# A streaming-encoder trunk: four k transposes and four k-k products each in one block, and the outer decays as two column tiles

### What does this kernel compute?

```python
kc = to_chunks(k, n)                                  # l2-normalised k
gc = jnp.cumsum(to_chunks(g, n), axis=-1)
decay = jnp.exp(jnp.where(causal, gc[..., :, None] - gc[..., None, :], -jnp.inf))
lower = jnp.where(strict, jnp.einsum('bnhid,bnhjd->bnhij', k_beta, kc) * decay, 0.0)
a_mat = jnp.eye(CHUNK) + lower
sol = lax.linalg.triangular_solve(a_mat, rhs, left_side=True, lower=True, unit_diagonal=True)
```

### What was edited?

`ktr` 0 to 3 all stand at step 8 (before: two at step 8, two at step 9), in banks 6, 7, 4 and 5. `kk` 0 to 3 all stand at step 10 (before: two at 10, two at 11), in banks 7, 4, 6 and 5. SyncE's wait for the four `kk`, with the copies of the diagonal blocks behind it, and the copy back move one load earlier, from j = 12 and 13 to j = 11 and 12. Each `off` product of 128x512 becomes two of 128x256 that fill the two column halves of the array, and its readers on ScalarE become four of 64x256 instead of two of 64x512.

```diff
-    s[8] = [("ktr", 0), ("ktr", 1), ("conv", 5), ("silu", 4)]
-    s[9] = [("ktr", 2), ("ktr", 3), ("knorm",), ("conv", 6), ("silu", 5)]
-    s[10] = [("conv", 7), ("silu", 6), ("kk", 0), ("kk", 1)]
-    s[11] = [("evac", 8), ("evac", 9), ("evac", 10), ("evac", 11), ("silu", 7), ("kk", 2), ("kk", 3), ("conv", 8)]
+    s[8] = [("ktr", t) for t in range(TT)] + [("conv", 5), ("silu", 4)]
+    s[9] = [("knorm",), ("conv", 6), ("silu", 5)]
+    s[10] = [("conv", 7), ("silu", 6)] + [("kk", t) for t in range(TT)]
+    s[11] = [("evac", 8), ("evac", 9), ("evac", 10), ("evac", 11), ("silu", 7), ("conv", 8)]
...
     if k == "ktr":
-        return ((6, 7, 4, 6)[x],)
+        return ((6, 7, 4, 5)[x],)
     if k == "kk":
-        return ((7, 4, 6, 7)[x],)
+        return ((7, 4, 6, 5)[x],)
...
                     load(L, CHUNK_M + j, CHUNK_M + j, 512 if j + 3 in HALVES else 1024)
-                    if j == 12:
+                    if j == 11:
                         for t in range(TT):
                             b = banks_of(("kk", t))[0]
                             sp.wait_ge(misc_out[b].h, misc_out[b].at(L, USE[("kk", t), b] + 1))
...
-                    elif j == 13:
+                    elif j == 12:
                         sp.wait_ge(dg_out.h, dg_out.at(L, 128))
                         sp.dma_start(tri[:, :, :], dg_home.rearrange("n c i j -> (n c) i j")).then_inc(tri_in.h, 16)
...
                     elif k == "off":
-                        i = step[1]
+                        i, n = step[1], SEQ // 2
                         use(L, step, 4 + i)
                         pe.wait_ge(gs01_done.h, gs01_done.at(L, 1))
-                        done(pe.matmul(bank(4 + i, 0, SEQ, 0, CH), con[:, K_STRICT:K_STRICT + CH], Cs01[:, 8 * i:8 * i + 8, :],
-                                       start=True, stop=True), 4 + i)
+                        for a in range(2):
+                            last = pe.matmul(bank(4 + i, n * a, n, CH * a, CH * a + CH), con[:, K_STRICT:K_STRICT + CH],
+                                             Cs01[:, 8 * i + 4 * a:8 * i + 4 * a + 4, :], start=True, stop=True)
+                        done(last, 4 + i)
...
-                        src = bank(4 + i, 0, SEQ, 0, CH).rearrange("p (a c) -> p a c", c=CH)
-                        act.activation(NN[0:CH, 8 * i:8 * i + 8, CH:P], src, ACT.Exp)
-                        act.activation(attnT[0:CH, 8 * i:8 * i + 8, CH:P], src, ACT.Exp).then_inc(misc_out[4 + i].h, 1)
+                        for dst in (NN, attnT):
+                            for a in range(2):
+                                src = bank(4 + i, 256 * a, 256, CH * a, CH * a + CH).rearrange("p (a c) -> p a c", c=CH)
+                                last = act.activation(dst[0:CH, 8 * i + 4 * a:8 * i + 4 * a + 4, CH:P], src, ACT.Exp)
+                        last.then_inc(misc_out[4 + i].h, 1)
```

### What did one profiled run look like?

One profiled execution on the slowest core, in us unless ns is written; L12 is line 12 of the kernel. 1 busy time (PEld: TensorE's weight loads), 2 busy tenths in 40 slices (PEclk: granted clock), 3 DMA queues, 4 the chain that ended last, 5 costly groups with the idle time before them and its releaser, 6 DMA issues.

```text
span 2264.3 us, 29327 instructions
## 1 busy us (share of the span) xinstructions
PE 2231.6 (99%) x11496; PEld 1866.5 (82%) x11496; DVE 1006.5 (44%) x1424; ACT 826.3 (36%) x1459; POOL 76.1 (3%) x106
## 2 busy tenths in 40 slices
PE   7999999999999999999999999999999999999998
PEld 7888888778888888888888888887788888888887
DVE  4434324694436443442253433247834365343423
ACT  5323224544533532231252322256445335232211
POOL 0000001001000100000000000010000001000000
PEclk9999999999999999999999999999999999999999
DMA  4232322321123332322233223232211233323222
GB/s 163 93 102 93 101 94 85 121 75 59 55 84 98 126 109 96 101 94 95 83 111 99 96 94 101 93 101 96 83 57 57 84 132 102 102 93 102 93 97 80
DMA packets 67705, 215.15 MB, mean 95 GB/s; under 512 B 15248, under 2 KB 16016, under 8 KB 66832
## 3 DMA queue, kind: packets, MB, share of 16 engines
q1 hardware_dynamic: 65584, 201.10, 27.1%
q0 software_dynamic: 2016, 12.58, 1.5%
HBM read 206.84 MB, written 6.82 MB: 94 GB/s over the span
## 4 chain that ended last, share of the span: by engine, by line
PE 91%; DVE 4%; ACT 2%; DMA 2%; issue 1%; SPq 0%; POOL 0%; DVEq 0%; ACTq 0%
PE ps L505 20%; PE ps L506 20%; PE ps L507 20%; PE ps L554 8%; PE ps L552 8%; PE ps L553 8%; DMA raw<-in_wstream_dram 1%; DVE tmp L1446 1%; PE ps L714 1%; PE ps L517 1%; PE ps L775 1%; DVE wlo L1262 1%; ACT uhi L947 0%; ACT tmp L938 0%; PE ps L796 0%
## 5 line engine op out<-in xcount | busy, mean ns | idle before, releaser
L1262 DVE TENSOR_TENSOR wlo<-raw,whi 128x1024 fp32r<-128x1024 f32 (+1 forms) x376 | 457.4, 1217 | 914.8 <-ACT whi L897 904.6
L505 PE MATMUL ps<-uhi,whi 128*128 128x512 f32 (+1 forms) x2208 | 830.3, 376 | 3.0 <-DVE wlo L1262 1.6
L506 PE MATMUL ps<-ulo,whi 128*128 128x512 f32 (+1 forms) x2208 | 820.6, 372 | 0.0
L507 PE MATMUL ps<-uhi,wlo 128*128 128x512 f32 (+1 forms) x2208 | 820.6, 372 | 0.0
L897 ACT ACTIVATE whi<-raw 128x1024 fp32r<-128x1024 f32 (+1 forms) x372 | 390.3, 1049 | 942.8 <-PE ps L507 551.6
L505 PEld LDWEIGHTS ps<-uhi,whi 128*128 128x128 f32 x2208 | 418.1, 189 | 78.8 <-issue 6.0
L507 PEld LDWEIGHTS ps<-uhi,wlo 128*128 128x128 f32 x2208 | 417.6, 189 | 72.2
L506 PEld LDWEIGHTS ps<-ulo,whi 128*128 128x128 f32 x2208 | 418.0, 189 | 70.6 <-issue 1.0
L552 PE MATMUL ps<-whi,hhi 128*128 128x512 f32 x704 | 274.4, 390 | 0.0
L554 PE MATMUL ps<-whi,hlo 128*128 128x512 f32 x704 | 274.0, 389 | 0.0
L553 PE MATMUL ps<-wlo,hhi 128*128 128x512 f32 x704 | 273.9, 389 | 0.0
(11 more groups left out here) (218 smaller groups left out, 1590.5 us busy)
## 6 DMA issues: line engine op xcount, KB each, us to landing
raw<-in_wstream_dram SPq DMA_DIRECT2D x368, 512.0 KB, 3.4
x_home<-x POOLq DMA_DIRECT2D x4, 1024.0 KB, 4.4
x<-x_home POOLq DMA_DIRECT2D x2, 2048.0 KB, 8.9
gain<-in_gp_dram POOLq DMA_DIRECT2D x6, 512.0 KB, 6.7
x<-in_x_dram SPq DMA_DIRECT2D x4, 512.0 KB, 8.1
raw<-in_wstream_dram SPq DMA_DIRECT2D x8, 256.0 KB, 2.8
out_dram<-x SPq DMA_DIRECT2D x8, 256.0 KB, 2.1
rcs<-in_rope_dram POOLq DMA_DIRECT2D x2, 512.0 KB, 3.9
```

The costliest lines, as they stand in the source:

```text
L505: pe.matmul(o, lh, bhi, start=first, stop=False)
L506: pe.matmul(o, lh, blo, start=False, stop=False)
L507: return pe.matmul(o, ll, bhi, start=False, stop=last)
L1262: dve.tensor_tensor(wlo[:, s, 0:cols], raw[:, s % RAWS, 0:cols], whi[:, s, 0:cols].bitcast(f32), ALU.subtract) \
```

### How fast was the old version?

| what | value |
|---|---|
| time, median of 3 runs | 2266.73 us (2265.84 to 2267.16) |
| the profiled execution's own time | 2266.13 us |
| its span | 2264.3 us |
| granted TensorE clock | 0.997 |
| busy: TensorE matmul / VectorE / ScalarE | 99% / 44% / 36% of the span |
| the chain that ended last | TensorE 91%, VectorE 4%, ScalarE 2%, DMA 2% |
| median from issue to landing, weight chunk of 512 KB / of 256 KB | 3.4 / 2.8 us |
| TensorE's waits for VectorE's step at L1562 (rope), both layers | 8.0 us |

### What did the forecast say?

VectorE's arrival at the rope products was taken to set the time, with TensorE waiting there. Per layer, 3.1 us more stall less 0.9 us gained made 2.2 us, 4.4 us in both layers: 2271.0 us, range 2265.5 to 2274.5 us.

### What happened to the run time?

Change in run time: +0.28%.

The changed kernel takes 2272.52 us (median of 8 runs, 2271.34 to 2273.49) against 2266.74 us (8 runs): 5.78 us more, a ratio of 1.0028 with a 95% interval of 1.0017 to 1.0039. It is a slowdown, small but clear.

The account below looks back on a forecast made before the run.

Parts of the forecast that it names:

- That VectorE, not TensorE, sets the time up to the rope products: Between chunks 8 and 17 of each mixer: TensorE waits 2.69 + 1.11 us at the ropes, so its savings only lengthen this.
- The earlier start of VectorE: At the first transposes: they come 0.9 us earlier, so VectorE's run of work starts at about 446.7 instead of 447.60.
- The stall: VectorE's wait for chunk 15: grows from 1.11 to some 4.2 us, 3.1 us more per layer.
- The time at which VectorE wanted the chunk: At chunk 15 in the first layer: VectorE wants it at about 474.0 us.
- The time at which the load left: In SyncE's queue, behind diagonal copies issuing for 3.77 us: the load of chunk 15 leaves at about 473.7 us.
- The estimate of a full chunk from issue to split: For chunk 15: 4.5 us from issue to split, giving 478.2 us; chunk 16 had taken 3.53 us.
- The sum: Per layer up to the ropes: 3.1 us more stall less 0.9 us gained, so VectorE and TensorE arrive 2.2 us later.
- Where TensorE would wait: At the rope products: TensorE's existing wait for VectorE there, 2.69 + 1.11 us, lengthens by what TensorE saves before.

### Why was the prediction right?

The forecast was 2271.0 us, 4.4 us more than before; 5.78 us more were measured. The main cause: the change moved the wait for the k-k products, with eight copies behind it, ahead of the load of weight chunk 15 in SyncE's queue, so that this load left 11 us after its buffer was free and VectorE stalled for it, 5.15 us where it had stalled 1.11 us for chunk 16. With the copies alone put back behind that load the changed kernel took 2262.96 us instead of 2272.52; with the copies alone moved forward in the old kernel it took 2278.12 us instead of 2266.02. The grouping and the column tiles were all in the first of these kernels and not in the second, so they are not the cause.

- **That VectorE, not TensorE, sets the time up to the rope products** held. With the copies alone put back, TensorE had its shorter decays and its undisturbed k-k products, and still stood 3.14 us at the ropes, waiting for VectorE. The 0.85 us per layer that the column tiles took off TensorE gained no time that could be told from none when they were put into the old kernel alone (ratio 0.9995, interval 0.9986 to 1.0005). The Trainium skill (page "TensorE: Matmul & The Clock Gate", section "Part 3: Packing small matmuls — row/col tiling") says that several matmuls run at the same time when they sit in different tiles of the array. The trace agrees: the block took 1.08 us instead of 1.93 us.
- **The earlier start of VectorE**, put at 0.9 us from the shorter decays, was 0.66 us: its first transpose product began 16.26 us behind the first decays instead of 16.92. The forecast left out that ScalarE now has eight short reads of the decays instead of four long ones. They took 3.03 us instead of 1.91, and VectorE's convolution and split behind them still ran when the transposes were there.
- **The stall** of VectorE for chunk 15 was put at 4.2 us and was 5.15 us. The time at which VectorE wanted the chunk was right: 474.0 us was forecast, 0.9 us before the 474.84 us at which the kernel before took it up; 472.70 us in a trace that runs 1.43 us early is 474.13. The time at which the load left, 473.7 us in the forecast, was 473.94 counted the same way. The estimate of a full chunk from issue to split, 4.5 us, was too short: it took 5.34 us (472.51 to 477.85), of which 4.25 us passed until ScalarE could start. That is the term that was mis-sized. The median landing of a full chunk was 3.4 us in the profile before and 3.5 us in the one after; right behind the eight copies it was 4.22 us, and 4.16 us in the old kernel with the copies alone moved. Why a load lands later there no run shows.
- **The sum**, 2.2 us per layer, came out in the traces as 3.5 us in the first layer and 3.4 us in the second, measured from the first decays to the third rope product. The terms give 3.6 us: 4.0 us more stall and 0.25 us for one more wait of a convolution for ScalarE, less 0.66 us from the earlier start. All three differ from the forecast in the same direction, so no error hid another. The 5.78 us between the medians lie nearer to the 4.4 us of the forecast than the 6.9 us of the traces do, but the interval of the ratio is 5 us wide (3.9 to 8.8 us), so this closeness proves nothing, and whether the slowdown is over 0.2% stays open.
- **Where TensorE would wait** was only half right. The wait was looked for at the ropes alone; 2.69 us of it stands at chunk 16, whose banks ScalarE empties only after a convolution of VectorE. It is the same lateness met earlier. Behind that wait TensorE's granted clock was 0.62 (489.70 to 494.20 us), so that chunk 16 up to the first rope product took 4.86 us instead of 3.16. Neither costs anything on top, since TensorE then stood 3.51 us at the ropes all the same.

What the rest of the change is worth follows from the same runs: with the copies behind chunk 15's load it gains 3.06 us in both layers together (ratio 0.9989, interval 0.9979 to 0.9998). The k-k products end earlier than in the kernel before, so that chunk 16 lands in time and the old stall of 1.11 us for it is gone too.

### What carries over to other kernels?

When work moves earlier in the program, look at what stands behind each wait in an in-order queue that also feeds the weights: the question is not whether the transfer itself is sooner, but which load is now held until its condition is met, and when that load is wanted. Here the copies did leave 2.5 us sooner against the rest of the program, and the kernel lost, because the chunk behind them was one that VectorE wanted earlier still. And a saving on an engine that is busy 99% of the span may be worth little ahead of a point where that engine waits for another. It counts only by what it brings forward for the engine waited for: here 0.85 us per layer off TensorE's decays, with nothing else changed, brought VectorE's work 0.64 us forward, and the time of both layers fell by 1.24 us, which cannot be told from none. Read the next wait before adding up.

### What did the hardware show that was not expected?

TensorE's clock fell where nothing of the change acts directly. Windows of the changed kernel, in the first layer around the ropes and in the second around a score product (window, length, busy time and count of each engine, granted clock, share and rate of DMA):

```profile
506.00:508.00 2.00, 2.00 (x7) 0.97 (x5) 1.07 (x1) 1.93 (x5) 0.00 (x0) 0.50 0.16 66
508.00:510.00 2.00, 2.00 (x7) 1.61 (x6) 1.97 (x4) 1.65 (x5) 0.00 (x0) 0.50 0.24 86
...
1676.00:1678.00 2.00, 2.00 (x8) 1.71 (x8) 1.51 (x6) 0.04 (x1) 0.95 (x1) 0.50 0.00 0
```

In the first two, TensorE had just stood 3.51 and 1.11 us at the ropes, and it runs at 0.50, the level of 1.2 GHz; the kernel before has such a stretch too, up to 507.05 us in the first layer and up to about 1629.9 us in the second. In the last, TensorE had stood for nothing: it had worked through 64x64 tiles of 32 columns for the 4 us before. From that score product to the next transposes of q it took 7.34 us, against 6.04 us in the kernel before, where the clock stayed at 1.00.

The fall does not hang on the whole change. The same stretch took 6.04 us in both layers of the kernel before and in the first layer of the changed kernel, and it took longer in one layer of each of the other three kernels (the score product, then the transposes): copies put back, second layer; copies alone moved, first layer; tiles alone, first layer.

```profile
1665.57 1.22 PE L777 MATMUL ps<-skz,sq 128*128 128x128 f32 x4
1672.91 0.60 PE L681 MATMUL ps<-con,kq 128*128 128x128 f32 x4
...
554.87 1.22 PE L775 MATMUL ps<-skz,sq 128*128 128x128 f32 x4
562.23 0.60 PE L679 MATMUL ps<-con,kq 128*128 128x128 f32 x4
...
547.04 0.84 PE L777 MATMUL ps<-skz,sq 128*128 128x128 f32 x4
554.65 0.60 PE L681 MATMUL ps<-con,kq 128*128 128x128 f32 x4
```

That is 7.34, 7.36 and 7.61 us, with a granted clock of 0.50 in each (1666 to 1668, 555 to 557 and 548 to 550 us): four of the ten layers on record, and each time the same execution showed it in one layer and not in the other. In all four TensorE had worked without a wait through the same small tiles before. Why it falls in one and not in the next no run here shows, and a single trace of each kernel can't tell how often. It is 1.3 of the 1.4 us by which the mixers of the changed kernel's trace ended later than the ropes explain: 8.3 us in both layers, measured from the first decays to the start of the last products of the inverse (L754 before, L756 after), against the 6.9 us up to the third rope product.
